# Probabilities as the stationary operand of the value product, with DMA transposes of the attention result

**Trace summary.** One profiled execution on the slowest core, in us unless ns is written; L12 is line 12 of the kernel. 1 busy time (PEld: TensorE's weight loads), 2 busy tenths in 40 slices (PEclk: granted clock), 3 DMA queues, 4 the chain that ended last, 5 costly groups with the idle time before them and its releaser, 6 DMA issues.

```text
span 1880.1 us, 27710 instructions; the slowest of 8 cores (1869.1 to 1880.1 us)
## 1 busy us (share of the span) xinstructions
PE 1846.7 (98%) x9328; PEld 869.6 (46%) x9328; DVE 590.8 (31%) x878; ACT 722.1 (38%) x1184; POOL 535.6 (28%) x617
## 2 busy tenths in 40 slices
PE   7999999999999999999999999999999999999998
PEld 4444444444454444445443444444444444444443
DVE  3122211220277777777750121211112121111202
ACT  4343443344476766666613032140413214041220
POOL 2644445233140000000015244260523416052340
PEclk9999999999999999999999999999999999999999
DMA  9966434534948489684779522202232310322201
GB/s 214 164 155 126 141 111 112 146 109 140 191 101 217 141 218 223 198 192 140 186 209 185 111 90 68 81 29 49 90 68 90 68 61 34 64 90 68 90 1 45
DMA packets 115975, 226.26 MB, mean 120 GB/s; under 512 B 64512, under 2 KB 76928, under 8 KB 109184
## 3 DMA queue, kind: packets, MB, share of 16 engines
q1 hardware_dynamic: 100608, 187.20, 33.5%
q0 software_dynamic: 14944, 36.70, 13.0%
q10 hardware_dynamic: 288, 0.59, 0.1%
HBM read 174.13 MB, written 72.35 MB: 131 GB/s over the span
## 4 chain that ended last, share of the span: by engine, by line
PE 92%; DMA 4%; issue 1%; DVE 1%; POOL 1%; ACT 0%; POOLq 0%; DVEq 0%; ACTq 0%; SPq 0%
PE ps L627 64%; PE ps L792 24%; PE ps L743 2%; DMA psrc<-w_pb 2%; PE ps L763 2%; DMA s_h<-xs 1%; PE ps L767 1%; PE ps L765 1%; DMA wk<-w_k 1%; POOL tree L1270 0%; DMA xs<-x_own 0%; DMA xs<-s_h 0%; ACT junk L814 0%; PE ps L643 0%; DVE ao L1042 0%
## 5 line engine op out<-in xcount | busy, mean ns | idle before, releaser
L627 PE MATMUL ps<-u2T,wup 128*128 128x512 bf16 x2048 | 446.0, 380 | 4.7 <-ACT relu L834 4.7
L792 PE MATMUL ps<-wdn,arena 128*128 128x512 bf16 x2048 | 443.3, 379 | 0.0
L1366 POOL TENSOR_TENSOR arena<-relu 128x512 bf16<-128x512 f32 x256 | 280.8, 1102 | 149.2 <-ACT relu L834 134.2
L627 PEld LDWEIGHTS ps<-u2T,wup 128*128 128x128 bf16 x2048 | 200.9, 98 | 248.3 <-issue 8.1
L792 PEld LDWEIGHTS ps<-wdn,arena 128*128 128x128 bf16 x2048 | 200.4, 98 | 241.6
L834 ACT ACTIVATE relu<-ps 128x512 f32<-128x512 f32 x256 | 152.4, 596 | 280.5 <-PE ps L627 268.4
L959 ACT ACTIVATE junk<-xs 128x1024 bf16<-128x1024 f32 x32 | 33.8, 1057 | 416.4 <-DVE xs L1228 416.4
L834 ACT ACTIVATE stage<-ps 128x512 bf16<-128x512 f32 x192 | 114.2, 597 | 198.5 <-PE ps L627 191.0
L1228 DVE TENSOR_TENSOR xs<-xs,ps 128x512 f32<-128x512 f32 x64 | 43.9, 686 | 386.4 <-PE ps L792 386.0
L895 ACT ACTIVATE PT<-ps 128x1024 bf16<-128x1024 f32 x128 | 124.0, 1020 | 96.6 <-PE ps L743 96.4
L1378 POOL TENSOR_TENSOR stat<-stat,half 128x1 f32<-128x1 f32 x32 | 17.6, 551 | 433.7 <-DVE stat L1071 433.7
(11 more groups left out here) (123 smaller groups left out, 1578.8 us busy)
## 6 DMA issues: line engine op xcount, KB each, us to landing
xs<-x_own SPq DMA_DIRECT2D x64, 512.0 KB, 10.0
xs<-s_h SPq DMA_DIRECT2D x60, 512.0 KB, 5.8
s_h<-xs SPq DMA_DIRECT2D x32, 512.0 KB, 4.2
out<-xs SPq DMA_DIRECT2D x32, 512.0 KB, 2.6
s_q<-stage SPq DMA_DIRECT2D x16, 512.0 KB, 3.4
s_pooled<-pooled_st SPq DMA_DIRECT2D x8, 1024.0 KB, 6.1
s_ga<-stage SPq DMA_DIRECT2D x16, 512.0 KB, 4.0
s_gp<-stage SPq DMA_DIRECT2D x16, 512.0 KB, 3.3
```

What stands on the lines that cost most here:

```text
L627: mm = pe.matmul(o, lhsT=lhs(kc), rhs=rhs(kc), start=(kc == 0), stop=(kc == nk - 1))
L792: mm = pe.matmul(bank(("dn", t, b, hf)), lhsT=arena[:, j * 8 + kc, b * 128:(b + 1) * 128], rhs=wdn[:, j, kc, hf * 512:(hf + 1) * 512], sta ...
L1366: pool.tensor_tensor(out=arena[:, c, :], in0=relu[:, n % 2, :], in1=relu[:, n % 2, :], op=ALU.mult).then_inc(sems["relued"], 1)
```

**Timings so far.**

| What | Value |
|---|---|
| Time, median of 3 runs | 1877.88 us (1875.9 to 1878.76) |
| The profiled execution's own time | 1881.67 us |
| Its span, slowest core | 1880.1 us |
| TensorE busy, whole span | 1846.7 us (98%) |
| VectorE, ScalarE, GpSimd busy | 590.8, 722.1, 535.6 us |
| Attention stage, 540 to 950 us: TensorE busy | 406.83 of 410 us, granted clock 1.00 |
| The same stage: VectorE, ScalarE busy | 308.13, 272.72 us |
| The same stage: mean DMA share | 0.69 |
| Share of the chain that ended last: TensorE, DMA | 92%, 4% |

**Reference program.**

```python
def sliding_window_attention(q, k, v, sinks, rel_bias):   # 128-token blocks, window 128, 16 meta keys
    ...
    s = jnp.einsum("bnqhgd,bnkhd->bnhgqk", qb, kb).astype(jnp.float32) * scale + bias[None]
    ...
    p = jnp.exp(s - m)
    probs = p / (jnp.sum(p, axis=-1, keepdims=True) + jnp.exp(sink - m))
    o = jnp.einsum("bnhgqk,bnkhd->bnqhgd", probs.astype(vb.dtype), vb)
    return o.reshape(B, NB * BLOCK, Q_WIDTH)[:, pad:]

def hybrid_layer(h, ...):
    ...
    y_attn = sliding_window_attention(q, k, v, sinks, rel_bias) @ w_attn_br
    merged = jax.nn.sigmoid(z_gp) * y_pool + jax.nn.sigmoid(z_ga) * y_attn
    h = h + merged @ w_out
    u2 = rms_norm(h, norm_mlp_g)
    h = h + jnp.square(jax.nn.relu(u2 @ w_up)) @ w_down
```

**Patch.** The probabilities become the stationary operand (128 keys x 128 queries) and the values with one column of ones the moving one (65 columns). A result bank then holds queries on the partitions, and for each of four pieces 64 features and the denominator. VectorE takes 8 reciprocals per query and step and writes the quotients in bf16 to a buffer `on`. A DMA transpose, issued from ScalarE's queue, turns each step's 128x512 buffer into features on the partitions in `ao`. The branch product waits for the transposes, and one more output group (`HELD` 4 in place of 3) is held behind a tile's last values. The transposes of the first MLP input move to ScalarE's queue too, and one pooling product moves from the projections to the first attention tile.

```diff
-HELD = 3
+HELD = 4
+HD = 65
...
-            if t:
-                out += [("d0", t - 1, 7), f[0], ("m0", t, 0), ("d1", t - 1, 7), f[1], ("m1", t, 0), f[2]]
-            else:
-                out += [("m0", t, 0), f[0], ("m1", t, 0)] + f[1:]
+            out += [f[0], ("m0", t, 0), f[1], ("m1", t, 0)] + f[2:]
             continue
...
-        out += f[1:2] + [("d0", t, s - 1), ("d1", t, s - 1)] + f[2:3]
-    return out + [("pv", t, 7), ("vc", 4 * t + 4)]
+        out += [("d0", t, s - 1), ("d1", t, s - 1)] + f[1:]
+    return out + [("pv", t, 7), ("vc", 4 * t + 4), ("d0", t, 7), ("d1", t, 7)]
...
-    VX = S("VX", [128, 4, 2, 192], BF16, 57 * KB)
+    VX = S("VX", [128, 4, 2, 2, HD + 1], BF16, 57 * KB)
...
-    ao = [S("ao0", [128, 8, TT], BF16, 152 * KB), S("ao1", [128, 8, TT], BF16, 0)]
-    rec0 = S("rec0", [128, 2, 512], F32, 176 * KB)
-    rec1 = S("rec1", [128, 2, 512], F32, 184 * KB)
+    ao = [S("ao0", [128, TB, 2, 2, 2, 2, 64], BF16, 152 * KB), S("ao1", [128, TB, 2, 2, 2, 2, 64], BF16, 0)]
+    on0 = S("on0", [128, 4, 512], BF16, 176 * KB)
+    on1 = S("on1", [128, 4, 512], BF16, 184 * KB)
+    rec = S("rec", [128, 2, 2, 4], F32, 206 * KB + 1408)
...
+    def attended(t, n):
+
+        return (on0 if t == 0 else on1)[:, n % 4, :]
+
+    def feature_rows(t, kc):
+        return ao[t % 2][:, :, kc // 4, :, kc % 4 // 2, kc % 2, :]
+
+    def value_banks():
+
+        return ps[:, 2048:3072].rearrange("p (r x) -> p r x", r=2)[:, :, 0:4 * HD].rearrange("p r (c e) -> p r c e", c=4)
...
-                    pe.wait_ge(*ev("out", "pv", t, 7, 1))
-                    mm = run(key, 8, lambda kc: wab[:, kc, c * 128:(c + 1) * 128], lambda kc: ao[t % 2][:, kc, :])
+                    if c == 0:
+                        for i in range(4):
+                            pe.wait_ge(ao_in[i], 32 * (t + 1))
+                    mm = run(key, 8, lambda kc: wab[:, kc, c * 128:(c + 1) * 128], lambda kc: feature_rows(t, kc))
...
-                    cols = slice(64 * r, 64 * r + 128)
                     for h in range(2):
-                        out = bank(key)[:, h * 256:(h + 1) * 256]
-                        own = VX[:, (B - 1 + h) % 2, p, cols]
-                        pe.matmul(out, lhsT=own, rhs=pt[:, h * 512:h * 512 + 256], start=True, stop=False)
-                        if h == 0:
-                            mm = pe.matmul(out, lhsT=VX[:, 2, p, cols], rhs=pt[:, 768:1024], start=False, stop=True)
-                        else:
-                            mm = pe.matmul(out, lhsT=VX[:, 3, p, cols], rhs=pt[:, 256:512], start=False, stop=True)
+                        own = VX[:, (B - 1 + h) % 2, p, r, 0:HD]
+                        other, at_col = (VX[:, 2, p, r, 0:HD], 768) if h == 0 else (VX[:, 3, p, r, 0:HD], 256)
+                        for g in range(2):
+                            out = bank(key)[:, (2 * h + g) * HD:(2 * h + g + 1) * HD]
+                            pe.matmul(out, lhsT=pt[:, h * 512 + g * 128:h * 512 + (g + 1) * 128], rhs=own, start=True, stop=False)
+                            mm = pe.matmul(out, lhsT=pt[:, at_col + g * 128:at_col + (g + 1) * 128], rhs=other,
+                                           start=False, stop=True)
                     mm.then_inc(sems["mm"], 1)
...
-                    elif stage_ == "pv":
+                    elif stage_ == "d1":
                         n = 8 * t + key[2]
-                        if n >= 2:
-                            tp, s2 = divmod(n - 2, 8)
-                            act.wait_ge(*ev("out", "pv", tp, s2, 1))
-                        if n == 8:
-                            act.wait_ge(sems["pooled"], 8 * nt)
-                        rec = rec_of(t)[:, n % 2, :]
-                        for r in range(2):
-                            act.wait_ge(*ev("mm", *key, r))
-                            act.activation(out=rec[64 * r:64 * r + 64, :], in_=bank(key + (r,))[64 - 64 * r:128 - 64 * r, :],
-                                           func=AF.Ln).then_inc(sems["logs"], 1)
-                        act.wait_ge(sems["logs"], 2 * n + 2)
-                        act.activation(out=rec, in_=rec, func=AF.Exp, scale=-1.0).then_inc(sems["recip"], 1)
+                        if n == 0:
+                            for i in range(4):
+                                act.wait_ge(turned[0][i], 16 * ((nt - 2) // 2))
+                                act.wait_ge(turned[1][i], 16 * ((nt - 1) // 2))
+                            for h in range(2):
+                                act.wait_ge(*half_stored("gp", nt - 1, h))
+                        elif n == 8:
+                            act.wait_ge(*ev("mm", "q", nt - 1, 7))
+                        elif key[2] == 0:
+                            act.wait_ge(*ev("mm", "ya", t - 2, 7))
+                        b, p = divmod(key[2], 2)
+                        act.wait_ge(*ev("out", "pv", t, key[2], 1))
+                        act.dma_start(out=ao[t % 2][:, b, p].rearrange("p a b c d -> p (a b) (c d)"), in_=attended(t, n),
+                                      transpose=True).then_inc(ao_in[n % 4], 16)
+                        if key == ("d1", nt - 1, 0):
+                            act.wait_ge(*ev("mm", "qk", nt - 2, 7, 1))
+                            act.wait_ge(sems["u2_out"], 64)
+                            for i in range(TB):
+                                act.dma_start(out=u2T[:, :, i * 128:(i + 1) * 128], in_=u2_s[i], transpose=True).then_inc(
+                                    turned2[i], 16)
...
-            def quotient(t, s, r):
-
-                b, p = divmod(s, 2)
+            def reciprocals(t, s):
+
                 n = 8 * t + s
-                q = slice(64 * r, 64 * r + 64)
-                dve.wait_ge(*ev("mm", "pv", t, s, r))
+                for r in range(2):
+                    dve.wait_ge(*ev("mm", "pv", t, s, r))
+                dve.reciprocal(out=rec[:, n % 2], in_=value_banks()[:, :, :, 64]).then_inc(sems["recip"], 1)
+
+            def quotients(t, s):
+
+                n = 8 * t + s
                 dve.wait_ge(sems["recip"], n + 1)
-                if s == 0 and r == 0:
-                    if t == 0:
-                        for h in range(2):
-                            dve.wait_ge(*half_stored("gp", nt - 1, h))
-                    elif t == 1:
-                        dve.wait_ge(*ev("mm", "q", nt - 1, 7))
-                    else:
-                        dve.wait_ge(*ev("mm", "ya", t - 2, 7))
-                dve.tensor_tensor(out=ao[t % 2][q, 4 * p:4 * p + 4, b * 128:(b + 1) * 128].rearrange("p g (h t) -> p g h t", h=2),
-                                  in0=bank(("pv", t, s, r))[q].rearrange("p (h g t) -> p g h t", h=2, g=4),
-                                  in1=rec_of(t)[q, n % 2, :].rearrange("p (h g t) -> p g h t", h=2, g=4),
-                                  op=ALU.mult).then_inc(sems["pv_out"], 1)
+                if n >= 4:
+                    dve.wait_ge(ao_in[n % 4], 16 * (n // 4))
+                if n == 8:
+                    dve.wait_ge(sems["pooled"], 8 * nt)
+                dve.tensor_tensor(out=attended(t, n).rearrange("p (c r d) -> p r c d", c=4, r=2), in0=value_banks()[:, :, :, 0:64],
+                                  in1=rec[:, n % 2].unsqueeze(3).to_broadcast([128, 2, 4, 64]),
+                                  op=ALU.mult).then_inc(sems["pv_out"], 2)
...
-            for n in range(8 * (nt - 1), 8 * (nt - 1) + 2):
-                window_sums(n)
+            window_sums(8 * (nt - 1))
```

More of the change, by code:

```diff
@@ L76, in projection_order @@
     u = t + 1
-    w = [("zp", u, c) for c in ZC[0:2]]
+    w = [("zp", u, ZC[0])]
     out += gates[2:8] + [("ga", u, c) for c in range(4)] + [w[0]] + [("ga", u, c) for c in range(4, 8)]
-    return out + gates[8:12] + [w[1]] + gates[12:]
+    return out + gates[8:]
 def last_projection_order(nt):
@@ L97, in fillers @@
         u = nt - 1
-        z = [("zp", u, c) for c in ZC[2:8]]
+        z = [("zp", u, c) for c in ZC[1:8]]
         q = [("k", u, 0), ("k", u, 1), ("v", u, 0), ("v", u, 1)] + [("q", u, c) for c in range(8)]
         y = [("yp", 0, c) for c in range(8 - HELD)]
-        return [[z[0], q[0]]] + [[z[s], q[2 * s - 1], q[2 * s]] for s in range(1, 6)] + [q[11:] + y[0:2], y[2:]]
+        return [[q[0], z[0]]] + [[z[s], q[2 * s - 1], q[2 * s]] for s in range(1, 6)] + [[z[6], q[11], y[0]], y[1:]]
     held = [("yp", 0, c) for c in range(8)] if t == 1 else out_groups(t - 2)
@@ L136, in mix_order @@
     held = out_groups(nt - 2)[8 - HELD:]
-    lists[-1] += held[0:1] + [("d0", nt - 1, 7), ("d1", nt - 1, 7)] + held[1:] + [("ya", nt - 1, c) for c in range(8)]
+    lists[-1] += held + [("ya", nt - 1, c) for c in range(8)]
     lists[-1] += [("up", 0, c) for c in range(EARLY_UP)] + out_groups(nt - 1)
@@ L344, in tabs_of @@
         return 2 * (n % 2)
-    def rec_of(t):
-        return rec0 if t == 0 else rec1
+    def attended(t, n):
[4 more added lines that the diff above has]
```

(44 more changed lines are left out.)

**Effect.** Slower: a run takes 4.4% more time than it did.

The changed kernel took 1971.01 us (median of 5 runs) against 1877.79 us: slower, ratio 1.0444 with a 95% interval of 1.0393 to 1.0495. Medians here are over all runs of a kernel, ratios over its fast runs alone (those in which neither group of four cores fell behind at a lower clock), so the two need not agree: here the ratio stands for some 1961 us. The eight cores, within 11 us of each other before, are now up to 73 us apart, and the time is that of the slowest.

A forecast was written before the change was run, and what follows sets the result against it. TensorE was taken to bound the attention stage, busy 406.8 of 410 us. Products saving 23 us and 3 us of added stalls gave -20 us: 1858 us, range 1846 to 1875, faster by over 0.2% at 0.84.

The forecast's parts named there:

- The value products: Attention stage, probabilities times values on TensorE: 32 ns per 65-column product, 0.51 us a step, 33 us against 55.7, 23 us less.
- VectorE and ScalarE are not the limit: Attention stage: ScalarE's logarithms and exponentials and half of VectorE's quotient time go, but neither ends a notable wait; counted as nothing.
- 3 us of stalls: Attention stage, TensorE waiting for DMA transposes at the last tile and wherever queues are crowded: 3 us added.
- The strongest way to the other side: Attention stage: short products at 56 ns save nothing, transposes behind weight casts stall some 10 us; 1889 us; slower 0.09.

**Why the prediction was wrong.**

The prediction was 1858 us, a gain of 20 us; the kernel took 1971 us. The main cause: the change puts 64 DMA transposes between a tile's quotients and the product that reads them, and in ScalarE's in-order queue, and they are slow to land and to be issued just when casts of weights and row loads are in flight, which slow down beside them. With plain copies of the same bytes in their place, from the same queue and at the same points, the ratio to the kernel before fell from 1.0444 to 1.0134, 58 us.

- **The value products: right.** It took 32 ns for a product of 65 columns with a fresh stationary operand, between 25 ns at 16 columns and 56 ns at 128. The trace after has 30 ns, 0.48 us a step for 0.87 us: 25 us gained, 23 forecast. The 32 ns were a choice inside 29 to 39 ns.
- **VectorE and ScalarE are not the limit: right as far as their work goes.** ScalarE's busy time fell from 722 to 609 us and VectorE's from 591 to 555 us, but TensorE had waited only 0.8 us for quotients before, so there was nothing to gain. Wrong in what it left out: ScalarE became the issuer of transposes. One issue took 1.2 us as the median and 14.4 us at worst, against 0.47 and 0.52 us for a plain copy, and the exponential of the next step stands behind it.
- **3 us of stalls: the step that failed.** This term of the sum was all that TensorE was to wait for transposes, in the whole stage and at its end. It was sized by the 5.1 us that a transpose took to land in the MLP stage, where the engines' share is 0.29, and by fillers of 7 to 9 us. The median landing after was indeed 5.6 us. But there are eight tile ends on each of eight cores and the slowest core is the time, so a single late landing right before its reader counts, and the worst took 79.7 us. On the slowest core TensorE waited 77.9 us for transposes, 72.5 us of them at once, and 22.8 us mainly behind ScalarE's held queue. On the other seven cores it also waited 12.5 to 20.8 us for products with the gates, a cost that the sum did not have. All its waits that the page of waits lists come to 133 us, against 24 us on the slowest core before: 109 us more, less the 25 us of the products, is 84 of the 89 us by which the span grew. Of the other 5 us at least a part is matmuls at the lower clock level behind long waits (8 of them took 3.57 us in place of 1.89 us).
- **The strongest way to the other side had the right mechanism at a tenth of its size.** It named transposes behind weight casts and a held ScalarE queue, for 10 us, together with slow products that did not come.

What set the size of the stalls was traced in further runs. GpSimd's DMAs that cast the MLP's weights are released at the first value product of tiles 4, 5, 6 and 8. With these casts all postponed to the end of the last tile, the 72 us wait of one core left the fourth tile and came at the last one, 65 to 73 us on all eight cores; with the casts released two steps later no wait was over 14.3 us in the profiled run, but the ratio was still 1.0297. Waits of 12.5 and 9.3 us stayed at tile ends with no cast on the way, beside row and gate loads, and with all casts postponed one core still waited 19.2 us at the start of the fourth tile. So the casts make the longest jams, and the transposes are late without them too. The hold of ScalarE by the MLP input's four transposes is worth 0.006 to 0.008 of the time by the runs' ratios (1.0134 to 1.0070 with plain copies, where the intervals are just apart; 1.0444 to 1.0364 with transposes, where they overlap), 12 to 15 us: moved behind the last step, the 20 us wait went, and 4 to 10 us of it came back before the MLP.

The change also turned an order round that nothing in the diff's words points to. Holding back one more output group frees the gate buffer later, so its load was issued 0.3 us behind the first of 3 MB of casts and no longer 2.2 us ahead. With transposes replaced by copies, TensorE waited 22.9 us in all for gates on the slowest core; releasing the casts two steps later removed this on every core and brought 15 us (1.007 to 0.999, intervals apart). With transposes and all casts postponed no core waited for gates either. So the gates are late behind the casts; that holding one more group back is what put them there is read from the program and the two traces, as no run changed it alone.

With plain copies, the MLP input's transposes behind the last step and later casts together, the ratio was 0.999 (0.9976 to 1.0004): no gain clear of noise. The 25 us of TensorE's time are real, but waits took most of them. On that run's slowest core 10.6 us are waits for copies that had not landed and 9.3 us a wait for the MLP input, which that run turns late.

What stays open is why the transposes cost so much. Their own lateness is only a part, as in the jam every queue slowed: a 2 MB cast took 70.4 us to land, and 36.4 us at the same place with plain copies. Each of the 64 transposes was 400 packets more than a copy, with the same bytes. In the 70 us of the jam ScalarE's queue got 1076 packets through sixteen engines, 67 each, about 1 us apart, beside packets of 4.5 and 14 KB on the other queues (3.15 MB in 701 and in 224). The Trainium skill, DMA: Bandwidth & Descriptors, section Queues, rings and completion order, says that each DMA engine takes the queues in turn, one whole packet at a time. No run here shows the turns, and they can't be all of it, since the engines' share was 0.49 and 0.54 in two stretches of 10 us within the jam while the transposes were outstanding. No run changed the packet size alone. Another arrangement, such as turning the results on TensorE, was not tried.

**What to carry to other kernels.**

A DMA put between a producer and a consumer that was an engine's direct write before is to be costed by its worst landing where its reader stands right behind it, beside the busiest traffic of that stage and over all cores, and not by a median from a quiet stage. The traffic beside it has to be costed too. A DMA that must be prompt wants bulk transfers that are released after it, not with it: two steps later brought the ratio from 1.0444 to 1.0297 here. It may also want a queue whose engine has no work of its own behind it; for the 64 transposes this was not tried. Before moving a buffer's last reader by even one group, list what its release starts and what is issued beside that: here a load fell from 2.2 us ahead of the casts to 0.3 us behind them, and taking the casts away from it was worth 15 us with plain copies.

**What the runs showed of the hardware.**

- A transpose of 128 KB landed in 2.4 us at best, 5.6 us as the median and 79.7 us at worst in one execution; a plain copy of the same bytes in 1.9, 6.4 and 29.4 us. ScalarE was held up to 14.4 us by issuing one transpose, and never over 0.53 us by issuing a copy.
- With casts, row loads and transposes together the 16 DMA engines moved 94 GB/s over 70 us, and 35 GB/s at a share of 0.54 in one stretch of 10 us, where the attention stage before moved 182 GB/s at 0.69. A 2 MB cast landed in 70.4 us there, and in 36.4 us at the same place beside plain copies.
- Products of 65 columns, each with its own 128x128 stationary operand, ran 30 ns apart. The Trainium skill, TensorE: Matmul & The Clock Gate, section Back-to-back issue gap, gives some 81 ns for a sustained product of 128 columns with its load; the trace before had 56 ns at 128 columns, and the measurement decides.
- After 20 and 72 us of idleness TensorE's granted clock stood at the lower of its two levels (1.2 GHz; a granted clock of 0.50 from 700 to 760 us, in the wait of 72 us), and the first 8 matmuls behind the 20 us wait took 3.57 us in place of 1.89 us.
